# Splitting the delta rule's preparation, and moving 32 modulation blocks from the first feed-forward to the delta rule

## The edit

The modulation blocks 16 to 47 leave the plan of the first feed-forward and stand behind the weights of `z`. Six of them are given out before the streams of the delta rule begin, the others by a stream of their own, one in every two turns. `ffn_gain` is computed after the delta rule. The preparation is cut in two: `prepare` keeps the level work and the `prep_wu` products, and a new stream `attend` for each direction has the decay, the mask and the attention product, with the A tiles of the ring `decays` in place of C and with the mask written into `attnT` in place of Y. The row scaling of k and v on GpSimd (`scale_rows`) is a step of its own behind the first `level_y`. The output buffers are still one set per direction, and `freed` says for which tile they are free.

```diff
@@ -1379,10 +1379,10 @@
             st = self.add("state_zero", f"recur{d}", dve=1, tile=state[d][:, :, :], free=free, sem=f"recur{d}_dve")
             state_ready.append(st.dve_done)
         tmp_free = [list(free), list(free)]
-        outs_free = [list(free), list(free)]
+        freed = [{order_of[0]: list(free)} for order_of in ([NT], [NT + 1])]
         o_ready = {}
         order = [[NT, NT + 1] + list(range(NT)), [NT + 1, NT] + list(range(NT - 1, -1, -1))]
-        prepared, lowers, inners = [{}, {}], [{}, {}], [{}, {}]
+        prepared, attended, lowers, inners = [{}, {}], [{}, {}], [{}, {}], [{}, {}]
 
         def wide(x):
             return x.unsqueeze(1).to_broadcast([P, DH, P])
@@ -1504,11 +1504,10 @@
             k3 = kvt[:, 0:DW].rearrange("p (h c) -> p h c", h=DH)
             v3 = kvt[:, DW:2 * DW].rearrange("p (h c) -> p h c", h=DH)
             split = [P, DH, NB, BLK]
-            one = self.add("expand", g, pool=4, sem=g, m=m, free=latest(mfree), landed=landed, k3=k3, v3=v3, c_landed=c_landed,
+            one = self.add("expand", g, pool=2, sem=g, free=latest(mfree), c_landed=c_landed,
                            parts=[(m[name][:, :, :].rearrange("p h (b c) -> p h b c", c=BLK), x[:, :, :].unsqueeze(2).to_broadcast(split))
                                   for name, x in (("W", wc), ("T", tc))],
-                           own=own[:, :].unsqueeze(1).unsqueeze(3).to_broadcast(split), ready=latest(self.gates_ready, consts, cols_ready),
-                           kbe_scale=by_row(bcol[:, d, t, :]), vb_scale=by_row(self.beta[:, t, DH * d:DH * d + DH]))
+                           own=own[:, :].unsqueeze(1).unsqueeze(3).to_broadcast(split), ready=latest(consts))
             t_done = ("%s_pool" % g, one.pool + 2)
             w_done, x = t_done, t_done
             inner[d].free[ji] = [t_done]
@@ -1520,6 +1519,10 @@
                               full=self.full(b))
                 self.release(b, st.act_done)
                 y_done = st.act_done
+                if lv == 0:
+                    mults = self.add("scale_rows", g, pool=2, sem=g, m=m, free=latest(mfree), landed=landed, k3=k3, v3=v3,
+                                     ready=latest(self.gates_ready, cols_ready), kbe_scale=by_row(bcol[:, d, t, :]),
+                                     vb_scale=by_row(self.beta[:, t, DH * d:DH * d + DH])).pool_done
                 yield
                 last = lv == 1
                 if last:
@@ -1537,47 +1540,53 @@
                     self.release(b2, t_done)
                     x = st.full[1]
                 yield
-            y_read = st.full[0]
-            again = self.add("decay_again", g, dve=1, sem=g, A=m["C"], free=[c_read], tri_in=wide(tri_in),
-                             decay=by_row(self.decay[:, t, DH * d:DH * d + DH]))
-            while outs_free[d] is None:
+            while t not in freed[d]:
                 yield
-            ofree = outs_free[d]
+            ofree = freed[d][t]
             (b1, f1), (b2, f2) = self.take(), self.take()
-            st = self.add("prep_wu", g, act=2, pool=1, sem=g, m=m, out=out, w_done=w_done, mults=one.pool_done, ofree=latest(ofree),
+            st = self.add("prep_wu", g, act=2, pool=1, sem=g, m=m, out=out, w_done=w_done, mults=mults, ofree=latest(ofree),
                           banks=[self.bank[b1], self.bank[b2]], bank_free=latest(f1, f2), full=[self.full(b1), self.full(b2)],
                           k3=k3, vb=v3, scale=by_row(ecol[:, 2 + d, t, :]))
             self.release(b1, (f"{g}_act", st.act + 1))
             self.release(b2, st.act_done)
             kv[d].free[i] = [st.pool_done, st.full[1]]
             yield
-            read = list(st.full)
+            tmp_free[d] = latest(st.full, self.total(f"{g}_act", f"{g}_dve", f"{g}_pool"))
+            prepared[d][t] = latest(st.act_done, st.pool_done)
+
+        def attend(d, t):
+            while t not in turned_ready or t not in freed[d]:
+                yield
+            out, g, is_x, ofree = outs[d], f"attn{d}", t < NT, freed[d][t]
+            tri_in, strict = triangles(d)
+            j, A, a_free = decays.next()
+            st = self.add("decay_again", g, dve=1, sem=g, A=A, free=latest(a_free), tri_in=wide(tri_in),
+                          ready=latest(self.gates_ready, consts), decay=by_row(self.decay[:, t, DH * d:DH * d + DH]))
+            made = st.dve_done
             b1, f1 = self.take()
-            st = self.add("prep_decay", g, act=1, dve=1 if is_x else 0, sem=g, m=m, out=out, ofree=latest(ofree), is_x=is_x,
-                          a_done=again.dve_done, ones=ones[:, :], bank=self.bank[b1], bank_free=f1, full=self.full(b1),
+            st = self.add("prep_decay", g, act=1, dve=1 if is_x else 0, sem=g, A=A, out=out, ofree=latest(ofree), is_x=is_x,
+                          a_done=made, ones=ones[:, :], bank=self.bank[b1], bank_free=f1, full=self.full(b1),
                           turned=turned_ready[t], q=qT[:, t, :] if is_x else None)
             self.release(b1, st.act_done)
-            read.append(st.full)
+            decays.free[j] = [st.full]
             if is_x:
                 b1, f1 = self.take()
-                st = self.add("prep_mask", g, act=1, dve=1, sem=g, m=m, free=latest(mfree, y_read), strict=strict, tri_in=wide(tri_in),
-                              a_done=again.dve_done, bank=self.bank[b1], bank_free=f1, full=self.full(b1))
+                st = self.add("prep_mask", g, act=1, dve=1, sem=g, A=A, out=out, ofree=latest(ofree), strict=strict,
+                              tri_in=wide(tri_in), a_done=made, bank=self.bank[b1], bank_free=f1, full=self.full(b1))
                 self.release(b1, st.act_done)
-                read.append(st.full)
+                decays.free[j] = [st.full]
                 yield
                 b1, f1 = self.take()
-                st = self.add("prep_attn", g, dve=1, sem=g, m=m, out=out, ofree=latest(ofree), bank=self.bank[b1], bank_free=f1,
-                              full=self.full(b1), mask_done=st.dve_done,
+                st = self.add("prep_attn", g, dve=1, sem=g, out=out, bank=self.bank[b1], bank_free=f1, full=self.full(b1),
+                              mask_done=st.dve_done,
                               pairs=[(kT[:, t, h * P:(h + 1) * P], qT[:, t, h * P:(h + 1) * P]) for h in range(DH)])
                 self.release(b1, st.dve_done)
-            tmp_free[d] = latest(read, self.total(f"{g}_act", f"{g}_dve", f"{g}_pool"))
-            outs_free[d] = None
-            prepared[d][t] = self.total(f"{g}_act", f"{g}_dve", f"{g}_pool")
+            attended[d][t] = self.total(f"{g}_act", f"{g}_dve")
 
         def recur(d, t):
-            while t not in prepared[d]:
+            while t not in prepared[d] or t not in attended[d]:
                 yield
-            ready = prepared[d][t]
+            ready = latest(prepared[d][t], attended[d][t])
             out, S_, g = outs[d], state[d], f"recur{d}"
             is_x = t < NT
             bo, fo = self.take() if is_x else (None, [])
@@ -1608,16 +1617,31 @@
                 self.release(bo, o_ready[t])
                 tail = [st2.full, o_ready[t]]
             outs_free_at[d] = latest(tail, st.full, st.dve_done)
-            outs_free[d] = outs_free_at[d]
+            at = order[d].index(t) + 1
+            if at < len(order[d]):
+                freed[d][order[d][at]] = outs_free_at[d]
 
         outs_free_at = [list(free), list(free)]
         turning, making, solving = units(), front(), substitute()
         for work, n in ((turning, 2), (making, 4), (solving, 1), (turning, 2), (solving, 1)):
             for _ in range(n):
                 next(work)
-        self.streams = [[turning], [making], [solving]] + [[prepare(d, t) for t in order[d]] for d in range(2)] + \
+        for _ in range(6):
+            self.modulate()
+
+        def modulations():
+            while self.mods < 6 * KD:
+                self.modulate()
+                yield
+                yield
+
+        self.streams = [[turning], [making], [solving], [modulations()]] + [[prepare(d, t) for t in order[d]] for d in range(2)] + \
+                       [[attend(d, t) for t in order[d]] for d in range(2)] + \
                        [[recur(d, t) for t in order[d]] for d in range(2)]
         self.finish_background()
+        while self.mods < 6 * KD:
+            self.modulate()
+        self.ffn_gain_ready = self.modulated_gain(self.ffn_gain, self.v_g_pre_ffn_2, 4, 1)
         self.o_ready = latest(*o_ready.values())
         self.cursor = after_o
         return o_sb
@@ -1859,6 +1883,10 @@
                 w.wait_ge(*token)
             for dst, part in st.parts:
                 pool.tensor_tensor(dst, part, st.own, ALU.mult).then_inc(done, 1)
+        elif kind == "scale_rows":
+            done = sems[f"{st.sem}_pool"]
+            for token in latest(st.free, st.ready):
+                w.wait_ge(*token)
             w.wait_ge(*st.landed)
```

(28 more changed lines are left out.)

## The computation

```python
def modulation(cond, w_mod, b_mod):          # w_mod: 1024 x 6144
    m = jax.nn.silu(cond) @ w_mod + b_mod
    return jnp.split(m[..., None, :], N_MOD, axis=-1)

def swiglu_ffn(h, w_ffn_in, w_ffn_out):      # the first feed-forward
    gate, up = jnp.split(h @ w_ffn_in, 2, axis=-1)
    return (jax.nn.silu(gate) * up) @ w_ffn_out

def gated_delta_rule(q, k, v, g, beta, s0):  # 4 heads of 128, chunks of 64, in both directions
    ...
    lower = jnp.where(strict, jnp.einsum('bhnid,bhnjd->bhnij', kb, k_c) * decay, 0.0)
    t_inv = lax.linalg.triangular_solve(lower + eye, ...)
    u_c = jnp.einsum('bhnij,bhnjv->bhniv', t_inv, v_c * b_c)
    w_c = jnp.einsum('bhnij,bhnjk->bhnik', t_inv, kb * jnp.exp(gcum)[..., None])
    k_dec = k_c * jnp.exp(g_last[..., None] - gcum)[..., None]
    attn = jnp.where(incl, jnp.einsum('bhnik,bhnjk->bhnij', q_c, k_c) * decay, 0.0)
    def step(s, xs_n):
        v_new = u_n - jnp.einsum('bhck,bhkv->bhcv', w_n, s)
        s_new = s * jnp.exp(gl_n)[..., None, None] + jnp.einsum('bhck,bhcv->bhkv', kd_n, v_new)
        o_n = (jnp.einsum('bhck,bhkv->bhcv', qd_n, s) + jnp.einsum('bhij,bhjv->bhiv', a_n, v_new))
        return s_new, o_n

def layer(x, ctx, c, c_ctx, ...):            # the second block
    sh1, sc1, gt1, sh2, sc2, gt2 = modulation(c, w_mod, b_mod)
    hx = rms_norm_2(x, g_pre_mix) * (1 + sc1) + sh1
    ...                                      # projections, delta rule, pooling
    x = x + gt1 * rms_norm_2(yx, g_post_mix)
    hx = rms_norm_2(x, g_pre_ffn) * (1 + sc2) + sh2
    x = x + gt2 * rms_norm_2(conv_glu_ffn(hx, w_up, conv_ffn, w_down), g_post_ffn)
```

## The kernel as it stood

| | |
|---|---|
| median of 3 runs | 4278.88 us (4271.37 to 4285.65) |
| the profiled execution | 4284.19 us, its span 4282.4 us |
| PE busy in the span | 3727.2 us (87%) |
| DVE busy | 1998.7 us (47%) |
| ACT busy | 1222.5 us (29%) |
| POOL busy | 300.8 us (7%) |
| first feed-forward, within | 1600 to 2200 us |
| delta rule | about 2710 to 3255 us |

### One profiled run, no edit

The page is one execution under the profiler, slowest core; times in us unless marked ns, Lnnn a source line. Parts: engine busy times, 40 slices in busy tenths (PEclk is TensorE's granted clock), DMA queues, the critical chain, the costliest instruction groups (busy, mean ns, idle before and its releaser), DMA issues. The chain is left out here.

```text
span 4282.4 us, 44104 instructions
## 1 busy us (share of the span) xinstructions
PE 3727.2 (87%) x17841; PEld 3056.4 (71%) x17841; DVE 1998.7 (47%) x3446; ACT 1222.5 (29%) x1866; POOL 300.8 (7%) x374
## 2 busy tenths in 40 slices
PE   6799998898578999999998688567786789999998
PEld 5677877777366788888877567466775568877876
DVE  5654243434564533333343655545556444445542
ACT  3133232233333322322232433221121222223321
POOL 1000000000000000000000000133331000000000
PEclk9899898899789999999999889778898899999999
DMA  3512111111243533333333211211112322233322
GB/s 110 89 52 65 44 56 54 51 52 54 83 154 127 184 137 118 143 113 133 123 113 106 92 58 67 93 48 28 28 37 80 117 90 79 86 116 125 97 94 74
DMA packets 147918, 382.03 MB, mean 89 GB/s; under 512 B 46734, under 2 KB 49539, under 8 KB 147716
## 3 DMA queue, kind: packets, MB, share of 16 engines
q1 hardware_dynamic: 125204, 305.07, 21.5%
q0 software_dynamic: 22512, 74.14, 5.8%
HBM read 325.07 MB, written 54.07 MB: 89 GB/s over the span
## 5 line engine op out<-in xcount | busy, mean ns | idle before, releaser
L2330 DVE TENSOR_TENSOR wlo<-raw,whi 128x1024 fp32r<-128x1024 f32 (+1 forms) x421 | 504.0, 1202 | 941.0 <-ACT whi L2099 939.1
L1882 PE MATMUL bank<-half_hi,whi 128*128 128x512 f32 x1672 | 668.6, 400 | 11.7 <-DVE x L2502 7.5
L1882 PE MATMUL bank<-half_hi,wlo 128*128 128x512 f32 x1672 | 665.0, 398 | 0.0
L1882 PE MATMUL bank<-half_lo,whi 128*128 128x512 f32 x1672 | 664.1, 397 | 0.0
L2099 ACT ACTIVATE whi<-raw 128x1024 fp32r<-128x1024 f32 (+1 forms) x421 | 433.3, 1035 | 575.3 <-PE bank L1963 272.0
L1882 PE MATMUL bank<-h_hi,whi 128*128 128x512 f32 x1032 | 420.2, 407 | 3.0 <-DVE h_lo L2456 1.6
L1882 PE MATMUL bank<-h_hi,wlo 128*128 128x512 f32 x1032 | 412.9, 400 | 0.0
L1882 PE MATMUL bank<-h_lo,whi 128*128 128x512 f32 x1032 | 412.1, 399 | 0.0
L1882 PEld LDWEIGHTS bank<-half_hi,whi 128*128 128x128 f32 x1672 | 317.1, 190 | 86.1 <-issue 9.8
L1882 PEld LDWEIGHTS bank<-half_lo,whi 128*128 128x128 f32 x1672 | 317.0, 190 | 74.8 <-issue 0.5
L1882 PEld LDWEIGHTS bank<-half_hi,wlo 128*128 128x128 f32 x1672 | 316.1, 189 | 72.4
(11 more groups left out here) (378 smaller groups left out, 5450.5 us busy)
## 6 DMA issues: line engine op xcount, KB each, us to landing
raw<-in_t_ffn_in_dram SPq DMA_DIRECT2D x88, 512.0 KB, 4.5
raw<-in_t_up_dram SPq DMA_DIRECT2D x88, 512.0 KB, 3.5
raw<-in_t_mod_dram SPq DMA_DIRECT2D x48, 512.0 KB, 3.6
raw<-in_t_ffn_out_dram SPq DMA_DIRECT2D x44, 512.0 KB, 3.6
raw<-in_t_down_dram SPq DMA_DIRECT2D x44, 512.0 KB, 3.5
raw<-in_t_glu_dram SPq DMA_DIRECT2D x32, 512.0 KB, 3.6
raw<-in_t_qk_dram SPq DMA_DIRECT2D x24, 512.0 KB, 3.5
scratch_x<-x POOLq DMA_DIRECT2D x24, 512.0 KB, 4.4
```

The lines of the kernel that those rows point to most:

```text
L1882: done = pe.matmul(out, lhsT, rhs, start=n == 0, stop=n == len(terms) - 1)
L2330: dve.tensor_tensor(st.lo, st.raw, st.hi.bitcast(F32), ALU.subtract).then_inc(sems["weight_dve"], 1)
```

## On the chip

About level: a run takes 0.36% less time than it did.

The kernel takes 4262.48 us (median of 8 runs, 4256.24 to 4266.68) against 4278.4 us (median of 8 runs, 4271.37 to 4285.65): the ratio is 0.9964, with a 95% interval of 0.9953 to 0.9974. It is faster by 16 us where 47 us were forecast. The two profiled executions are 22 us apart in span, since that of the kernel before lies 6 us above its median.

A forecast was written before the change was run, and what follows sets the result against it. TensorE was taken to bound the first feed-forward (busy 597 of 600 us), with 132 us idle in the delta rule. The sum -54 + 25 - 18 = -47 us gave 4232 us, range 4200 to 4262 us.

The forecast's parts named there:

- -54 us in the first feed-forward: First feed-forward: taking 32 modulation blocks out of TensorE's stream at 1.70 us each saves 54 us.
- +25 us for the blocks in the delta rule: Delta rule: the 32 blocks want 64 us there, and 20 to 30 us of it lengthen the stage.
- -18 us for the split: Delta rule: splitting the preparation takes away some waits; put at 20 us in the text, 18 in the sum.
- the feed-forward's gain would be nearly all real: First feed-forward: nearly all of the 54 us arrives, because VectorE, ScalarE and the DMA have slack there.
- Half to two thirds of the 64 us is absorbed: Delta rule: TensorE's idle time, 132 us, takes up that share of the moved blocks' 64 us.
- the case against it: Delta rule: blocks stretch it by the full 64 us, recurrence placed 10 us worse, kernel 4299 us; chance of slower 0.06.
- The wait that it named: Delta rule: TensorE's weight loads wait 45 us for GpSimd's C tiles, where blocks can stand and the split helps.
- The price of a block: First feed-forward: one modulation block, 8 matmuls of two columns, costs TensorE 1.70 us.

## Afterwards

### Why the prediction was right in direction and three times too large

The forecast was 4232 us, from -54 us in the first feed-forward, +25 us for the blocks in the delta rule and -18 us for the split (the sentence that gives its reason says 20); measured were 4262 us. The kernel became faster, as forecast, but by 16 us instead of 47, and two steps of the prediction failed: that the feed-forward's gain would be nearly all real, and that the two effects in the delta rule could be priced apart and added. All lengths of stages below are of one profiled execution each.

**The main cause: the move of the 32 modulation blocks gained nothing, and what gain there is comes from the split.** With the blocks moved and the preparation in one piece the kernel took 4278.2 us, the same as before (ratio 1.0002). With the preparation split and the blocks left in the feed-forward it took 4236.5 us. With both it takes 4262.5 us, so beside the split the move costs 26 us. The move takes 44 us out of the feed-forward and puts 30 us into the delta rule where the preparation is in one piece, and 65 us where it is split:

| delta rule, us | blocks in the feed-forward | blocks beside it | the blocks cost |
|---|---|---|---|
| preparation in one piece | 527.3 | 557.4 | 30.1 |
| preparation split | 473.8 | 539.3 | 65.5 |
| the split is worth | 53.5 | 18.1 | |

**In the delta rule, the step that failed is the sum of +25 and -18 us as of two separate effects.** In the order in which the prediction tells them, blocks first and the split on top, both sizes nearly came out: 30.1 and 18.1 us. The other way round they are 53.5 and 65.5 us. "Half to two thirds of the 64 us is absorbed" thus holds for the old preparation (34 us were) and fails for the split one, where the blocks cost their full 64 us. The prediction let the split take waits away and let the blocks fill waits, and did not say that they might be the same ones: the split alone takes TensorE's idle time in the stage from 122.8 to 84.2 us (stage less busy time). That this is why the two work against each other fits the numbers and is not shown, since the order of the steps changes too. The net of the stage, +12 us measured against +7, is close because the split was sized low by as much as the blocks beside it were, and the prediction gives no reason for that; this is luck.

The runs divide the 65.5 us in three. Taken out in another order the parts would have other sizes:

- 20.3 us are the order (13 us by the medians). A tenth stream that takes the 52 turns and does nothing in them makes the stage 494.1 us. Round robin then deals the other streams' steps differently, and TensorE, which works in plan order, waits longer for GpSimd's C, VectorE's A and the state. Given out after every 18 turns of the other nine streams instead, all 32 blocks leave the stage at 513.3 us and the kernel at 4234.6 us, 26 us less in the stage than with the change. The prediction spoke of streams that might place the recurrence worse, but only in the case against it, with 10 us.
- 21.5 us come with the loads, the waits for them and one term of each block (515.6 us with 7 of 8 products of each block left out, against 494.1 us with empty turns). Part of it is the start: six blocks stand ahead of the streams, and with one term each the first recurrence starts 13 us later than with empty turns. How the rest divides between the loads, the banks that the blocks take and VectorE's wait for each block's product in its own order (51.6 us) was not tried.
- 23.7 us are the other seven eighths of the products (539.3 - 515.6). TensorE is busy with the blocks for 73.6 us in the stage, with seven eighths of them for 64 us, so nearly two thirds of this part was absorbed, as I had estimated. That share fitted the engine's time and was wrong as the price of the move, which I took to be the engine's time alone.

**The split is worth 53.5 us alone, and 18.1 us beside the blocks.** The reason given was that decay, mask and attention work leave the chain of the level work and that the row scaling no longer stands before the first C tile. The wait that it named became shorter: TensorE's weight loads waited 45.1 us for C before, and 24.4 us with the split alone. Spread over ten tiles in each direction, 53.5 us are about 5 us a tile. The size was guessed, not summed, so that 18 us is right beside the blocks is luck. How the 53.5 us divide between the stream for the attention work and the later row scaling was not tried.

**The feed-forward gave 44 us, not 54.** The price of a block was nearly right (1.77 us measured, 1.70 forecast). The step that failed is that nearly all of it would be real because the other engines have slack. This is the largest single piece of the miss. Their slack is a mean; at the borders the order of their work counts. The modulation blocks, used raw, had kept one of the four weight blocks fetched ahead out of the slots for split weights, and had covered 1.8 us of a wait before the first down products. Without them TensorE waits 3.9 us at the border between the halves, and the granted clock falls from 2.4 to 1.2 GHz for 6.8 us; it fell four times in the stage and not once before. With three blocks fetched ahead at the borders instead of four, the wait between the halves is gone, the feed-forward takes 754.1 us and the kernel 4247.9 us. The waits are the same in every trace of this code, the falls are not, and the stage takes 759.4 to 763.5 us with them. The Trainium skill, "PSUM — Partial Sum Buffer", in "Engine vs sequencer instructions", calls the queues of ScalarE, VectorE and GpSimd strict FIFO; the trace agrees, with ScalarE's squares of the residual at 1901.49 us, right behind the split of weights at 1900.52 us that had waited 8.74 us.

**The output products** behind the delta rule took 4 us more (145.9 to 150.2 us), a term that the sum lacked. With the split alone they take 147.5 us and with the blocks in the delta rule 148 to 150 us, so 1 to 3 us go with the blocks standing in front of their weights in the fetch order. Why was not tried.

**The miss, added up.** The profiled pair is 22 us apart, 25 less than the 47 forecast: 10 us of them in the feed-forward, 5 in the delta rule (+12 against +7), 4 in the output products, 3 in the wait before the first gate product and 3 in code that is the same. The medians are 16 us apart, since the profiled execution of the kernel before lies 6 us above its median.

The case against the forecast had the blocks stretch the delta rule by their full 64 us. Beside the split preparation that size came true, and the kernel still got faster, because that case gave the split nothing and it is worth 53.5 us.

### What to carry to other kernels

Work that moves into another stage's idle time can cost its full engine time there, as here with 65 us of 64: its turns in a round robin shift everyone's order, and its loads and waits come on top of its products. Measure the order by itself with a stream of empty turns, and try the work given out from a counter beside the streams: here that left the others' order alone and the stage 26 us shorter. Nothing here says that the old order is better in general. When two changes act in one stage, run each alone before the sum is believed, as both may live off the same idle time: here one alone was worth about 40 us, the other nothing, and together they were worth 16. When filler work is taken out of a stage that is bound by one engine, look at the phase borders for what it had covered, the count of buffers held ahead included.

### What was not expected of the hardware

A short wait does not always cost the clock, not even the same wait in the same code. The wait of 2.4 us before the down products was followed by a fall to 1.2 GHz after the change at 1773 and at 2156 us, with 1.5 to 1.6 us lost each time; before the change the same wait, ended at 2195 us, was followed by none, and neither was the one at 1768 us with three blocks fetched ahead. The wait of 3.9 us between the halves was followed by 6.8 us at 1.2 GHz after the change; with one term of eight in the delta rule's blocks, where the feed-forward's code is that of the change, the same wait was followed by none:

```profile
1903.11 0.47 PE L1910 MATMUL bank<-half_hi,whi 128*128 128x512 f32 x1 [3.46 <-DVE x L2530]
1903.42 0.40 PE L1910 MATMUL bank<-half_lo,whi 128*128 128x512 f32 x1
```

So a term for the clock behind a wait is a range. Before the change the granted clock stayed at 2.4 GHz for the whole first feed-forward up to its end; after, it fell four times in it.

In the delta rule TensorE was granted 0.89 with the split alone, 0.86 with the whole change, and 0.91 with the blocks in the old order, with the same 32 blocks in the last two. Here the place of the filler changed the clock by more (0.05) than its presence did (0.03).

Executions of one kernel differ by up to 26 us here (4267.22 to 4292.82 us of the kernel before in one session), 0.6%, more than the change itself moved, and the part before the first modulation product, with the same code, ended between 1218.5 and 1224.3 us in ten traces.
